# The end of a token mixer handled by token tile, with its sums in the last four PSUM regions

**Profiler page.** One profiled execution on the slowest core, in us unless ns is written; L12 is line 12 of the kernel. 1 busy time (PEld: TensorE's weight loads), 2 busy tenths in 40 slices (PEclk: granted clock), 3 DMA queues, 4 the chain that ended last, 5 costly groups with the idle time before them and its releaser, 6 DMA issues.

```text
span 1670.9 us, 20636 instructions
## 1 busy us (share of the span) xinstructions
PE 1613.1 (97%) x7853; PEld 1345.4 (81%) x7854; DVE 1257.2 (75%) x1305; ACT 936.4 (56%) x926; POOL 117.5 (7%) x103
## 2 busy tenths in 40 slices
PE   7999997999999999999989999999999999999997
PEld 6888876888879888877878888888888888878885
DVE  6688767878668666667868889888898888854454
ACT  2354564433443545646767767677776777743433
POOL 0053110110002521100000000000000000000000
PEclk9999999999999999998999999999999999999999
DMA  9876547798439544366988989899898989954510
GB/s 388 335 276 229 192 151 300 285 349 322 153 118 364 187 152 151 126 264 244 371 307 310 377 320 370 333 354 374 316 372 318 365 334 358 374 201 177 195 57 27
DMA packets 64203, 451.00 MB, mean 270 GB/s; under 512 B 8305, under 2 KB 8433, under 8 KB 9969
## 3 DMA queue, kind: packets, MB, share of 16 engines
q1 hardware_dynamic: 64112, 449.85, 70.9%
HBM read 448.78 MB, written 1.05 MB: 269 GB/s over the span
## 4 chain that ended last, share of the span: by engine, by line
PE 91%; DVE 5%; ACT 2%; issue 1%; DMA 0%; SPq 0%; DVEq 0%; ACTq 0%
PE ps L886 26%; PE ps L888 26%; PE ps L887 26%; PE ps L1125 3%; DVE w_lo L1403 2%; PE ps L991 2%; ACT w_hi L589 1%; PE ps L1312 1%; PE ps L929 1%; PE ps L1103 1%; PE ps L1104 1%; PE ps L1101 1%; PE ps L1177 1%; PE ps L1323 0%; PE ps L1166 0%
## 5 line engine op out<-in xcount | busy, mean ns | idle before, releaser
L1403 DVE TENSOR_TENSOR w_lo<-raw_a,w_hi 128x2048 fp32r<-128x2048 f32 x180 | 413.6, 2304 | 136.4 <-ACT w_hi L589 128.5
L1403 DVE TENSOR_TENSOR w_lo<-raw_b,w_hi 128x2048 fp32r<-128x2048 f32 x189 | 432.4, 2291 | 86.6 <-ACT w_hi L589 85.2
L589 ACT ACTIVATE w_hi<-raw_a 128x2048 fp32r<-128x2048 f32 x180 | 343.4, 1912 | 126.9 <-PE ps L888 81.2
L589 ACT ACTIVATE w_hi<-raw_b 128x2048 fp32r<-128x2048 f32 x189 | 361.7, 1914 | 66.9 <-PE ps L888 66.9
L886 PE MATMUL ps<-w_hi,xt_hi 128*128 128x512 f32 (+1 forms) x864 | 342.4, 396 | 7.5 <-DVE xt_lo L1444 5.9
L888 PE MATMUL ps<-w_hi,xt_lo 128*128 128x512 f32 (+1 forms) x864 | 335.5, 388 | 0.0
L887 PE MATMUL ps<-w_lo,xt_hi 128*128 128x512 f32 (+1 forms) x864 | 335.3, 388 | 0.0
L886 PE MATMUL ps<-w_hi,xg_hi 128*128 128x512 f32 x632 | 255.0, 403 | 4.0 <-DVE xg_lo L1814 4.0
L888 PE MATMUL ps<-w_hi,xg_lo 128*128 128x512 f32 x632 | 248.3, 393 | 3.7 <-issue 3.7
L887 PE MATMUL ps<-w_lo,xg_hi 128*128 128x512 f32 x632 | 246.8, 390 | 0.0
L886 PEld LDWEIGHTS ps<-w_hi,xt_hi 128*128 128x128 f32 x864 | 164.0, 190 | 41.2 <-DVE xt_lo L1444 6.8
(11 more groups left out here) (235 smaller groups left out, 1613.4 us busy)
## 6 DMA issues: line engine op xcount, KB each, us to landing
raw_b<-in_experts_dram SPq DMA_DIRECT2D x168, 1024.0 KB, 4.9
raw_a<-in_stream_dram SPq DMA_DIRECT2D x118, 1024.0 KB, 5.9
raw_a<-in_experts_dram SPq DMA_DIRECT2D x98, 1024.0 KB, 4.8
raw_b<-in_stream_dram SPq DMA_DIRECT2D x33, 1024.0 KB, 7.2
start_w<-in_stream_dram SPq DMA_DIRECT2D x6, 1024.0 KB, 16.1
table<-in_mix_table_dram SPq DMA_DIRECT2D x2, 576.0 KB, 8.0
X<-in_x_dram SPq DMA_DIRECT2D x1, 1024.0 KB, 6.9
G<-in_post_mix_dram SPq DMA_DIRECT2D x2, 512.0 KB, 6.2
```

The costliest lines, as they stand in the source:

```text
L589: act.activation(w_hi[:, at % SPLIT_SLOTS, :], raw(j), ACT.Copy).then_inc(hi_done, 1)
L1403: dve.tensor_tensor(w_lo[:, a, :], raw(j), w_hi[:, a, :].bitcast(F32), ALU.subtract).then_inc(lo_done, 1)
```

**Starting point.**

| what | before |
|---|---|
| time, median of 3 | 1673.76 us (1672.4 to 1674.2) |
| profiled execution: its own time, and its span | 1672.78 us, 1670.9 us |
| TensorE matmul busy | 1613.1 us (97%) |
| VectorE busy | 1257.2 us (75%) |
| ScalarE busy | 936.4 us (56%) |
| mean granted TensorE clock | 0.988 |
| one matmul of 512 columns, steady stretch | starts 0.23 us apart, 24 of them 5.5 us |
| ScalarE: upper part of a slab; table load; sigmoid of two tiles; copy with scale of 8 heads | 1.91; 1.28; 2.01; 2.45 us |
| VectorE: rest of a slab; 128 x 512 product, sum or `xt_lo`; scale of 8 heads | 2.29; 0.69; 1.66 us |
| ScalarE: `xt_hi` 128 x 512 | 0.60 us |

**Task.**

```python
def token_mixer(h, w_in, w_att_proj, w_ret_proj, w_mix_out):
    proj = h @ w_in
    ...
    ret = retention(q_r, k_r, v_r, retention_gammas())
    ret = ret * lax.rsqrt(jnp.mean(ret * ret, axis=-1, keepdims=True) + EPS)
    ret = (jax.nn.silu(g_r.astype(jnp.float32)) * ret.reshape(B, S, RET_V_WIDTH)).astype(h.dtype)
    merged = jax.nn.sigmoid(gate_a) * (att @ w_att_proj) + jax.nn.sigmoid(gate_r) * (ret @ w_ret_proj)
    return merged @ w_mix_out
```

**Modification.** The three parts: the turns of the retention input and of the merged input are taken for one tile and four column blocks at a time, use other PSUM regions, and stand between matmuls of the products around them. The sums of the retention projection and of the output product lie in regions 6, 7 (tile 0) and 4, 5 (tile 1), and the first and last slab of the retention projection and the first of the output product are done tile by tile. ScalarE computes the attention gates and loads the square root table ahead of the last eviction of the input projection, and splits slab m+2 before the norm; slab m+7 is split between the halves of the merged input. VectorE sums the squares of the last two heads itself, and scales the second half of tile 0 and all of tile 1; the gated product is written over the gate (GR) and no longer over the retention output (QR).

```diff
+        def sums(which, t):
+
+            return pair(2 + t if which else 3 - t)
...
             if step // TR_LAYER == 1 and step % TR_LAYER < 4:
                 return 4 + step % TR_LAYER
+            if TR_RET <= step % TR_LAYER < TR_H2:
+                return (4, 5, 0, 1, 2, 3, 0, 1)[step % TR_LAYER - TR_RET]
             return 7 if TR_RQ <= step % TR_LAYER <= TR_ATT and step < 2 * TR_LAYER else 6 + (step - TR_H2) % 2
...
                     v = nat[:, :, QR + 2 * p * RDV:QR + 2 * (p + 1) * RDV]
-                    pool.tensor_tensor(sq[:, :, 2 * p * RDV:2 * (p + 1) * RDV], v, v, ALU.mult).then_inc(sq_ready, 1)
+                    if p < RH // 2 - 1:
+                        pool.tensor_tensor(sq[:, :, 2 * p * RDV:2 * (p + 1) * RDV], v, v, ALU.mult).then_inc(sq_ready, 1)
                     if p == 0:
                         pool.wait_ge(silu_ready, TILES * (l + 1))
-                    pool.wait_ge(sq_ready, RH // 2 * l + p + 1)
                     g = nat[:, :, GR + 2 * p * RDV:GR + 2 * (p + 1) * RDV]
-                    pool.tensor_tensor(v, v, g, ALU.mult).then_inc(gated, 1)
+                    pool.tensor_tensor(g, v, g, ALU.mult).then_inc(gated, 1)
                 if l == 0:
                     spread_gate(1)
 
...
+                    if s == WIN_SLABS - 1:
+                        act.wait_ge(ev_act, WIN_GROUPS * l + 13)
+                        act.wait_ge(ev_dve, WIN_GROUPS * l + 13)
+                        gates(GA)
+                        table_in(ACT.Sqrt, 5 + l)
                     win_out(s)
...
-                gates(GA)
-                table_in(ACT.Sqrt, 5 + l)
+                ahead(ATT_M[l] + 2)
                 act.wait_ge(r_var_ready, l + 1)
                 act.activation(r_std[:, :, :], r_var[:, :, :], ACT.Sqrt).then_inc(r_std_ready, 1)
 
                 act.wait_ge(r_rstd_ready, l + 1)
                 act.wait_ge(gated, RH // 2 * (l + 1))
-                for h in range(RH):
-                    v = nat[:, 0, QR + h * RDV:QR + (h + 1) * RDV]
+                for h in range(RH // 2):
+                    v = nat[:, 0, GR + h * RDV:GR + (h + 1) * RDV]
                     ins = act.activation(v, v, ACT.Copy, scale=r_sum[:, 0, h:h + 1])
-                ins.then_inc(ret_ready, 1)
+                ins.then_inc(ret0_first, 1)
+
+                def half_high(step0, t, i):
+                    ks, ts = half_tile(t, i)
+                    step = step0 + 2 * t + i
+                    tr_high(step, xt_hi[:, ks, ts], ps(turn_bank(step)).rearrange("p (k n) -> p k n", k=4))
+
+                for t in range(TILES):
+                    for i in range(2):
+                        half_high(tr + TR_RET, t, i)
                 ahead(ATT_M[l] + 3)
                 gates(GB)
                 table_in(ACT.Sqrt, l)
                 ahead(ATT_M[l] + 6)
-                for s in range(4):
-                    tr_high(tr + TR_MIX + s, xt_hi[:, 2 * s:2 * s + 2, :])
+                half_high(tr + TR_MIX, 0, 0)
+                half_high(tr + TR_MIX, 0, 1)
+                ahead(ATT_M[l] + 7)
+                half_high(tr + TR_MIX, 1, 0)
+                half_high(tr + TR_MIX, 1, 1)
                 ahead(ATT_M[l] + 8)
...
-            def rows_slab(m, q, total, step, x_of=xt):
-
-
-                pe.wait_ge(tr_done, step + 1)
+            def tile_rows(m, q, t, first, last, beside=lambda i, half: None):
+
+                for i in range(2):
+                    for half in range(2):
+                        beside(i, half)
+                        ins = product([ps(6 - 2 * t + half)], [xt(t, 2 * q + i)], m, i * 1024 + half * 512, 512,
+                                      first and i == 0, last and i == 1)
+                return ins
+
+            def turn_half(step0, t, i, at):
+
+                step = step0 + 2 * t + i
+                for b in range(4):
+                    c = at + (4 * i + b) * P
+                    ins = pe.transpose(ps(turn_bank(step))[:, b * P:(b + 1) * P], nat[:, t, c:c + P], ident)
+                ins.then_inc(tr_psum, 1)
...
                 m = ATT_M[l]
                 pe.wait_ge(ev_act, WIN_GROUPS * (l + 1))
                 pe.wait_ge(ev_dve, WIN_GROUPS * (l + 1))
-                rows_slab(m, 0, 2, tr + TR_ATT,
-                          lambda t, k: (att_hi[:, k, t * P:(t + 1) * P], att_lo[:, k, t * P:(t + 1) * P]))
-                pe.wait_ge(ro_done, RH // 2 * (l + 1))
-                pe.wait_ge(ret_ready, TILES * (l + 1))
-                turn_all(tr + TR_RET, lambda t, k: nat[:, t, QR + k * P:QR + (k + 1) * P])
-                pe.wait_ge(mrg_att, l + 1)
-                for q in range(3):
-                    rows_slab(m + 1 + q, q, KD, tr + TR_RET + q)
+                pe.wait_ge(tr_done, tr + TR_ATT + 1)
+                slab_ready(m)
+                for k in range(2):
+                    for half in range(2):
+                        xs = [(att_hi[:, k, t * P:(t + 1) * P], att_lo[:, k, t * P:(t + 1) * P]) for t in range(TILES)]
+                        if (k, half) == (1, 1):
+                            pe.wait_ge(ro_done, RH // 2 * (l + 1))
+                            pe.wait_ge(ret0_first, l + 1)
+                            turn_half(tr + TR_RET, 0, 0, GR)
+                        ins = product([ps(2 * t + half) for t in range(TILES)], xs, m, k * 1024 + half * 512, 512, k == 0, k == 1)
+                ins.then_inc(pe_done, 1)
+                pe.wait_ge(ret0_second, l + 1)
+                turn_half(tr + TR_RET, 0, 1, GR)
+
+                def turn_ret1(i, half):
+                    if (i, half) == (1, 0):
+                        pe.wait_ge(mrg_att, TILES * l + 1)
+                        pe.wait_ge(ret_ready, l + 1)
+                        turn_half(tr + TR_RET, 1, 0, GR)
+
+                pe.wait_ge(tr_done, tr + TR_RET + 1)
+                slab_ready(m + 1)
+                tile_rows(m + 1, 0, 0, True, False, turn_ret1)
+                turn_half(tr + TR_RET, 1, 1, GR)
+                pe.wait_ge(tr_done, tr + TR_RET + 3)
+                tile_rows(m + 1, 0, 1, True, False).then_inc(pe_done, 1)
+                rows_slab(m + 2, 1)
                 pe.wait_ge(tr_done, tr + TR_RET + 4)
+                rows_slab(m + 3, 2)
+
+                def turn_merged0(i, half):
+                    if (i, half) == (1, 1):
+                        pe.wait_ge(mrg_att, TILES * (l + 1))
+                        pe.wait_ge(mrg_ready, 4 * l + 1)
+                        turn_half(tr + TR_MIX, 0, 0, GA)
+
+                def turn_merged1(i, half):
+                    if (i, half) == (1, 1):
+                        pe.wait_ge(mrg_ready, 4 * l + 3)
+                        turn_half(tr + TR_MIX, 1, 0, GA)
+
                 slab_ready(m + 4)
-                last_rows(lambda t, i: xt(t, 6 + i), m + 4, 0)
-                for s in range(4):
-                    pe.wait_ge(mrg_ready, 2 * l + s // 2 + 1)
-                    turn(tr + TR_MIX + s, [nat[:, t, GA + (2 * s + kk) * P:GA + (2 * s + kk + 1) * P]
-                                           for kk in range(2) for t in range(TILES)])
-                rows_slab(m + 5, 0, KD, tr + TR_MIX)
+                tile_rows(m + 4, 3, 0, False, True).then_inc(tile_done, 1)
+                tile_rows(m + 4, 3, 1, False, True, turn_merged0).then_inc(pe_done, 1)
+                pe.wait_ge(mrg_ready, 4 * l + 2)
+                turn_half(tr + TR_MIX, 0, 1, GA)
+                pe.wait_ge(tr_done, tr + TR_MIX + 1)
+                slab_ready(m + 5)
+                tile_rows(m + 5, 0, 0, True, False, turn_merged1)
+                pe.wait_ge(mrg_ready, 4 * l + 4)
+                pe.wait_ge(tr_done, tr + TR_MIX + 3)
+                tile_rows(m + 5, 0, 1, True, False).then_inc(pe_done, 1)
+                turn_half(tr + TR_MIX, 1, 1, GA)
 
                 def merged(i, t, c):
-                    if (t, c) == (0, 0):
-                        pe.wait_ge(tr_done, tr + TR_MIX + i + 2)
+                    if c == 0:
+                        pe.wait_ge(tr_done, tr + TR_MIX + 2 * t + min(i + 1, 2))
                     return xt(t, 2 * (i + 1) + c)
-                seam_rows([(m + 6 + i, False, i == SEAM - 1) for i in range(SEAM)], merged, 0, lambda t, i: None)
...
+                    def sums_of_squares(q):
+                        dve.wait_ge(sq_ready, (RH // 2 - 1) * l + q + 1)
+                        v = sq[:, :, 2 * q * RDV:2 * (q + 1) * RDV].rearrange("p t (h n) -> p t h n", h=2)
+                        dve.tensor_reduce(r_sum[:, :, 2 * q:2 * q + 2], v, AX, ALU.add).then_inc(dve_step, 1)
+                        steps[0] += 1
+
+                    if p == RH // 2:
+                        sums_of_squares(p - 2)
                     if 1 <= p <= RH // 2:
                         dve.wait_ge(ro_psum, RH // 2 * l + p)
                         j = 2 * (p - 1)
                         dst = nat[:, :, QR + j * RDV:QR + (j + 2) * RDV].rearrange("p t (h n) -> p t h n", h=2)
```

(130 more changed lines are left out.)

1 line of the change is left out of this document (removed).

**After the run.** New time over old: 0.994, so faster.

The changed kernel takes 1662.15 us (median of 7, 1660.67 to 1666.76), the kernel before 1673.4 us on the same chip (median of 7, 1670.2 to 1674.2): 11.3 us less, ratio 0.994 with a 95% interval of 0.9926 to 0.9954, which is 7.7 to 12.4 us less. The profiled execution of the changed kernel is one of its longer ones (1665.39 us, span 1663.5 us); against the profiled span of before, 1670.9 us, only 7.4 us are gone.

A forecast was written before the change was run, and what follows sets the result against it. TensorE, 97% busy, was taken to bound the kernel. Of 10.5 us a layer lost at two joins, 6.0 would remain, gaining 4.5 us a layer, 9 us in all: 1664.8 us, between 1660.5 and 1669.5.

The forecast's parts named there:

- The sum at the joins: Both joins of each layer's mixer: 10.5 us lost a layer, 6.0 us left after the change, 4.5 us gained.
- The 32 turns: Turns that remain in each layer after the change: about 0.12 us each, 3.7 us.
- the small waits: Small TensorE waits left after the change: 0.5 us added to what remains a layer.
- The half clock at the second gap: First output product slab, after the retention projection: clock falls to 0.51, slab ends near 722.2 instead of 721.5, 0.7 us.
- the 5.3 us that the forecast took for the second gap: Layer 1, from the retention projection's end at 710.7 to the output product's start at 716.0.
- The late eviction: Table loads and gates (4.8 us) overfill ScalarE's idle 3.35 us; last eviction and attention product come about 0.9 us later.
- VectorE at the second tile: First output slab, before its second tile: VectorE's 7.6 us of merge steps and splits make TensorE wait about 0.9 us.
- The way to a slower kernel: Turns inside products: late VectorE, ScalarE or split steps stop TensorE; three more 2 us waits a layer give 1677 us; slower 0.03.

**Why the prediction was right.**

Forecast were 1664.8 us (9 us less) within 1660.5 to 1669.5; measured 1662.15 us, 11.3 us less (7.7 to 12.4 us by the interval).

**The main cause.** TensorE, 97% busy, waited at two joins in each layer's mixer: between the attention product and the retention projection, and between the retention projection and the output product, where the input of the next product is normed or merged, turned and split. The change does the turns by tile and between matmuls, so that products run where TensorE waited. The stretch from the end of the retention to the finished sum of tile 0 fell from 53.36 to 48.83 us in layer 0 and from 53.45 to 48.82 us in layer 1, 9.2 us together. It is shown by undoing: with the turns of the merged input in one block between the products again, the kernel took 1669.3 us; with those of the retention input in one block, 1667.3 us; the waits came back as 2.97 us (1.09 in the changed kernel) and 2.10 us (none). The other PSUM regions, VectorE's own sums of squares and merge by tile, and the moved splits of two weight slabs were not undone alone; what each of them adds isn't shown.

**The sum at the joins: right.** Expected were 10.5 us a layer in which TensorE makes no product or runs at half clock, 6.0 us of it left after the change, and 4.5 us won; the stretches show 4.53 and 4.63 us won. Counted from matmul to matmul as the time beyond the steady 0.23 us, layer 1 had about 10.9 us and has about 6.1 us (the steady step itself is 0.2285 us after and 0.2277 us before, which takes 0.15 us back over the 181 matmuls of the stretch). The terms of what is left came out near their forecasts. The 32 turns cost 3.5 us (forecast 3.7): eight blocks at 0.36 us, and 0.08 us more at the first matmul behind each. The late start of the attention product is 0.74 us (0.9), the wait at the second tile of the first output slab about 1.0 us (0.9), and the small waits are 0.8 us (0.5).

**The half clock at the second gap: right in sum, seen in part.** Behind this gap the granted clock was 0.5, the lower of the two levels, 1.2 instead of 2.4 GHz. The forecast put 0.7 us a layer on it, read from the first slab of the output product. With the gaps of the old kernel filled by short unread matmuls, the stretch shrank by 1.3 us a layer. The other 0.6 us are no error of the sum: they were inside the 5.3 us that the forecast took for the second gap, as its last eight turns already ran at half clock (1.59 us to the next product, 0.98 us with the gaps filled). So about 3.3 us of each layer's gain are filled waits and 1.3 us clock.

**The late eviction: right in what it costs.** The gates, now computed ahead of the last eviction, were expected to push it by 0.9 us and the attention product by as much. The eviction ended 1.95 us after the first of the last retention matmuls started, instead of 0.58, so 1.4 us later; but the attention product had not needed it at once, and started at 2.00 instead of 1.26 us, so 0.74 us later. The early gates are what the first join rests on: with them after the eviction, TensorE waited 3.49 us inside the attention product and the kernel took 1675.5 us, no faster than before. With that wait filled by unread matmuls the stretches were 2.6 us longer than the changed kernel's; idle, 5.3 and 4.2 us. The same wait costs 1.6 to 2 times as much when TensorE is idle in it, as matmuls behind it then run at half clock (0.50 in the window behind it).

The Trainium skill, TensorE: Matmul & The Clock Gate, section "What's actually happening", says that a gate halves the array's clock by how busy the engine has lately been. By that rule the clock at the joins should follow idleness and not the amount of useful work, and the traces agree: a fill that produces nothing kept it at 1.00.

**VectorE at the second tile: right.** Expected wait 0.9 us, measured 0.82 us of idleness, with 0.27 us more at the first tile. The way to a slower kernel was said to be a late step of VectorE or ScalarE, or a late split of a weight slab, inside a product; no split came late. That the danger is real is shown by the gates moved back behind the eviction.

**What the forecast did not have.** The 2.3 us between 9.0 and 11.3 are inside the interval of the measurement, and the traces give the joins 9.2 us, so they need no further gain there; that the time came out below the forecast and not above it isn't explained. In single executions the difference shifts by about 2 us with the half clock at the router (2.05 us in the two profiled ones). Both profiled kernels also have a stop of TensorE at the second expert (3.66 us in the trace of before). 30 unread matmuls at the start of TensorE's program, far from any join, removed that stop and made the old kernel 3.8 us faster. With the same 30 in both kernels, the change gained 9.4 us (1669.8 to 1660.4 us). How often either kernel has the stop in unprofiled executions was not seen, so what the stop and the clock add to those 2.3 us is open.

**What to carry to other kernels.**

Where one engine is nearly always busy, list its few waits in one trace and ask which independent work of the same engine could stand inside them; here two joins a layer gave 9 us, and only because the engine that feeds the first join was also moved ahead. Count a wait of TensorE together with what follows it: read the granted clock from the end of the wait on, small work inside the gap included, and not for the first slab alone. For changes of half a per cent, add the same unread instructions to both kernels: what adding them to one kernel moves isn't the change's.

**What the runs showed of the hardware.**

A stop with the releaser "issue" at the start of the second expert, where TensorE's program enters a loop body, came (3.66 us before; in the changed kernel 2.65 us, of which about 2.1 us stand in the trace of before as a wait for VectorE, and 1.37 us) and went with 30 added matmuls more than 800 us earlier. In the five traces of kernels with added unread matmuls (28 to 66 of them) it is gone; in the five without them it is there. The later passes through the same loop show no wait above 0.31 us in the traces of before and after. The Trainium skill, Runtime: NRT & Kernel Launch, section "Instruction fetch mechanics", says that a taken branch to a page of code that isn't loaded waits for its fetch. That would fit the place and the sensitivity; no run here shows the fetch as the cause, and it stays argued.

A float32 matmul of 128 columns of the identity leaves two records (12 of them x24, 2.84 us), a transpose of a 128 x 128 block one (x4 for four).

The half clock behind the same gap is not there every time: with the merged turns in one block it came in layer 0 and not in layer 1, 52.12 against 50.53 us, so one gap costs 1.7 or 3.3 us. In the old kernel with 30 unread matmuls at its start it came behind the first gap too, in layer 0 alone (stretch 54.77 against 53.44 us), where the trace of the old kernel has none.
